# The first two gates of each FFN by eight products, with the differences of the normalised input made inside these steps

### What does this kernel compute?

```python
def swiglu(x, w_in, w_out):
    gate, up = jnp.split(x @ w_in, 2, axis=-1)      # w_in 1024 x 5632, w_out 2816 x 1024
    return (jax.nn.silu(gate) * up) @ w_out

def hybrid_layer(x, p, ...):
    x = x + 0.5 * swiglu(rms_norm(x, p['ffn1_norm']), p['ffn1_w_in'], p['ffn1_w_out'])
    ...
    x = x + merged @ p['w_out']
    x = x + 0.5 * swiglu(rms_norm(x, p['ffn2_norm']), p['ffn2_w_in'], p['ffn2_w_out'])
```

### What was edited?

Each FFN's first two gates (`WHOLE = 2`) are computed by eight plain products with `hh` and `hl`. The differences for the other nine gates are made in these two steps, two pairs of chunks in each, in the places between the tiles of the gate; the code that made them at the three older places is gone, and the update behind the mixers becomes a loop of two rounds. One place of the ring per FFN is skipped instead of three.

```diff
-SUMS_BEHIND = {3: (0,), 5: (1,), 7: (2, 3)}
+WHOLE = 2
...
-        units.append(("gate", s, 0))
+        units.append(("gate" if s >= WHOLE else "whole", s, 0))
...
-        if kind == "up" and s in (2, 5, 8):
+        if kind == "up" and s == 5:
             at += 1
...
-                            if s == 0 and x_ in NORM_BLOCK:
+                            if s == WHOLE and x_ in NORM_BLOCK:
                                 pe.wait_ge(t_ready, L * 16 + (8 * f + 2 * kk + NORM_BLOCK[x_] // 2 + 1))
...
-                    mov_h, mov_l = (hh, hl) if kind == "up" else (ah, al)
+                    mov_h, mov_l = (ah, al) if kind == "last" else (hh, hl)
...
# ScalarE, in the FFN
+                        if kind == "whole" and m % 2:
+                            if m == 3:
+                                moving_first(f, s, s % 3, L)
+                            act.wait_ge(freed[st.slot(2 * n + m // 2)], st.turn(2 * n + m // 2, L) + 1)
+                            buf = kept[:, 0:2, :] if m == 1 else tmp[5][:, 0:N]
+                            act.activation(buf, buf, ACT.Silu).then_inc(silu_ready, 1)
+                        elif kind == "whole":
+                            norm_sums(f, 2 * s + m // 2, L)
...
# ScalarE, last units and before the first FFN
-                                for kk in SUMS_BEHIND.get(c, ()):
-                                    norm_sums(L * 16 + 16, kk)
...
-            for kk in range(4):
-                norm_sums(0, kk)
...
# VectorE: the differences of one pair of chunks, now in one function
+            def norm_sums(f, kk, L):
+
+                ce, co = 2 * kk, 2 * kk + 1
+                ge, go = norm_gain(L, 16 * f + ce), norm_gain(L, 16 * f + co)
+                d, t12, t34 = tmp[4], tmp[2], tmp[3]
+                dve.tensor_tensor(d[:, 0:HF], x[:, ce, HF:N], x[:, ce, 0:HF], ALU.subtract)
+                dve.tensor_scalar(d[:, HF:N], x[:, ce, HF:N], ge, None, ALU.mult)
+                dve.drain()
+                dve.tensor_scalar(t12[:, 0:HF], d[:, 0:HF], ge, None, ALU.mult)
+                dve.scalar_tensor_tensor(out=t34[:, 0:HF], in0=x[:, co, HF:N], scalar=go, in1=d[:, HF:N], op0=ALU.mult, op1=ALU.subtract)
+                dve.drain()
+                dve.scalar_tensor_tensor(out=t12[:, HF:N], in0=x[:, co, HF:N], scalar=go, in1=t12[:, 0:HF], op0=ALU.mult, op1=ALU.subtract)\
                     .then_inc(t_raw, 1)
                 dve.drain()
+                dve.scalar_tensor_tensor(out=t34[:, HF:N], in0=x[:, co, 0:HF], scalar=go, in1=t12[:, HF:N], op0=ALU.mult, op1=ALU.subtract)\
                     .then_inc(t_raw, 1)
+                for half, raw in enumerate((t12, t34)):
+                    dve.wait_ge(t_hi, L * 16 + (8 * f + 2 * kk + half + 1))
+                    dve.tensor_tensor(tl[:, 2 * half:2 * half + 2, kk, :], two(raw[:, 0:N]), th[:, 2 * half:2 * half + 2, kk, :].bitcast(F32),
                                       ALU.subtract).then_inc(t_ready, 1)
...
+            def whole_tile(st, n, m, L):
+
+                if m % 2:
+                    k = 2 * n + m // 2
+                    wait_tile(st, k, L)
+                    buf = kept[:, 0:2, :] if m == 1 else two(tmp[5][:, 0:N])
+                    dve.tensor_tensor(buf, two(tmp[6][:, 0:N]), cols(st.slot(k)), ALU.mult).then_inc(freed[st.slot(k)], 1)
...
# VectorE, in the FFN, behind the weight splits of the tile
+                        elif kind == "whole" and m % 2 == 0:
+                            if m == 2:
+                                even_hidden(f, s, L)
+                            norm_sums(f, 2 * s + m // 2, L)
...
# VectorE, last units and before the first FFN
-                                for kk in SUMS_BEHIND.get(c, ()):
-                                    norm_sums(L, L * 16 + 16, 2 * kk, L + 1, 0)
-                                    norm_sums(L, L * 16 + 16, 2 * kk + 1, L + 1, 0)
...
-            for c in range(KD):
-                if c % 2 == 0:
-                    even_sums(c, gains[:, 0, c:c + 1])
-                else:
-                    odd_sums(c, gains[:, 0, c - 1:c], gains[:, 0, c:c + 1])
-                    norm_sums_lo(0, c // 2)
```

### What does the profiler show before the change?

How to read it: one execution, slowest core, us unless ns; L and a number is a source line. 1 busy time by engine, 2 the same in 40 slices (tenths; PEclk the granted TensorE clock), 3 DMA queues, 4 the chain that set the end, 5 groups by cost and what they waited for, 6 DMA issues and landing times.

```text
span 2948.6 us, 58981 instructions
## 1 busy us (share of the span) xinstructions
PE 2809.5 (95%) x20704; PEld 2714.1 (92%) x20704; DVE 2171.7 (74%) x3719; ACT 1341.7 (46%) x2409; POOL 113.8 (4%) x104
## 2 busy tenths in 40 slices
PE   5999999999999999999989999899999999999996
PEld 4999989998999999999889999898889999999996
DVE  5788778666655588788778888677665447888887
ACT  4444444555532344444444444335554223444444
POOL 1000002000000110000000000100000002000001
PEclk8999999999999999999989999999999999999997
DMA  2232223333222222222222222233332222222222
GB/s 90 85 102 72 80 80 98 94 89 91 80 86 85 88 72 87 94 82 84 73 73 87 79 94 87 62 97 90 89 109 78 76 82 88 82 90 77 93 83 68
DMA packets 299393, 250.23 MB, mean 85 GB/s; under 512 B 20899, under 2 KB 296563, under 8 KB 299175
## 3 DMA queue, kind: packets, MB, share of 16 engines
q1 hardware_dynamic: 297031, 242.44, 26.7%
q0 software_dynamic: 2144, 4.98, 0.5%
HBM read 240.04 MB, written 7.34 MB: 84 GB/s over the span
## 4 chain that ended last, share of the span: by engine, by line
PE 57%; DVE 16%; DVEq 9%; issue 9%; ACT 5%; SPq 1%; POOLq 1%; DMA 1%; ACTq 1%; POOL 0%
PE ps L611 31%; PE ps L659 15%; DVE wlo L1411 5%; DVEq L1397 4%; PE ps L696 4%; ACT whi L1024 2%; DVE wsum L1402 2%; DVEq L1449 1%; DVE bl L1421 1%; POOLq L1945 1%; DVE kept L1434 1%; DVEq L1515 1%; PE ps L824 1%; PE ps L762 1%; PE ps L763 1%
## 5 line engine op out<-in xcount | busy, mean ns | idle before, releaser
L1327 DVE TENSOR_TENSOR wlo<-wraw,whi 128x1024 fp32r<-128x1024 f32 (+1 forms) x188 | 223.4, 1189 | 317.0 <-ACT whi L988 316.2
L1411 DVE TENSOR_TENSOR wlo<-wraw,whi 128x512 fp32r<-128x512 f32 (+2 forms) x500 | 322.3, 650 | 154.8 <-ACT whi L1024 148.0
L988 ACT ACTIVATE whi<-wraw 128x1024 fp32r<-128x1024 f32 (+1 forms) x188 | 191.5, 1020 | 390.5 <-PE ps L611 379.5
L611 PE MATMUL ps<-hh,whi 128*128 128x288 f32 x1664 | 360.7, 298 | 0.0
L611 PE MATMUL ps<-hh,wlo 128*128 128x288 f32 x1664 | 356.6, 296 | 0.0
L611 PE MATMUL ps<-hl,whi 128*128 128x288 f32 x1664 | 356.3, 296 | 0.0
L1024 ACT ACTIVATE whi<-wraw 128x512 fp32r<-128x512 f32 (+2 forms) x500 | 281.0, 567 | 148.2 <-PE ps L659 93.9
L1024 ACT ACTIVATE whi<-wsum 128x384 fp32r<-128x384 f32 (+1 forms) x368 | 207.3, 573 | 255.2 <-DVE wsum L1402 198.8
L659 PE MATMUL ps<-bh,whi 128*128 128x288 f32 x1008 | 306.9, 305 | 16.7 <-DVE wlo L1411 11.6
L696 PE MATMUL ps<-hh,whi 128*128 128x288 f32 x1408 | 304.0, 298 | 10.0 <-DVE wlo L1327 5.3
L696 PE MATMUL ps<-hl,whi 128*128 128x288 f32 x1408 | 303.2, 297 | 0.0
(11 more groups left out here) (363 smaller groups left out, 6322.9 us busy)
## 6 DMA issues: line engine op xcount, KB each, us to landing
wraw<-in_ffn_w_in SPq DMA_DIRECT2D x88, 1024.0 KB
wraw<-in_ffn_w_out SPq DMA_DIRECT2D x48, 768.0 KB
wraw<-in_w_in SPq DMA_DIRECT2D x28, 1024.0 KB
wraw<-in_w_in SPq DMA_DIRECT2D x56, 512.0 KB
wraw<-in_w_branch SPq DMA_DIRECT2D x24, 512.0 KB
wraw<-in_w_out SPq DMA_DIRECT2D x9, 1024.0 KB
wraw<-in_ffn_w_out SPq DMA_DIRECT2D x16, 512.0 KB
kv<-in_cache_k SPq DMA_DIRECT2D x128, 64.0 KB, 1.9
```

The source lines that it names most:

```text
L611: last = pe.matmul(ps[slot][:, half, 0:HF], weights, rhs[:, k, half * HF:(half + 1) * HF], start=(start and c == 0 and n == 0), stop=(stop ...
L988: act.activation(split_tile(into, j, rowwise), raw_tile(slot, j, rowwise), ACT.Copy).then_inc(hi_ready, 1)
L1327: dve.tensor_tensor(split_tile(lo, j, rowwise), raw_tile(slot, j, rowwise), split_tile(hi, j, rowwise).bitcast(F32), ALU.subtract).then_in ...
L1411: ins = dve.tensor_tensor(ring(wlo, i), weights_of(st, i), ring(whi, i).bitcast(F32), ALU.subtract)
```

### How fast was the old version?

| what | value |
|---|---|
| median of 3 runs (lowest, highest) | 2952.47 us (2952.12, 2953.77) |
| the profiled execution | 2950.33 us, span 2948.6 us |
| TensorE matmul busy | 2809.5 us, 95% of the span, 20704 matmuls |
| VectorE busy | 2171.7 us, 74% |
| ScalarE busy | 1341.7 us, 46% |
| mean granted TensorE clock | 0.984 of full speed |
| DMA | 250.23 MB, mean 85 GB/s |

### What was expected?

TensorE was taken to bound the kernel. Gains of 20 us at the start, 12 between layers and 14 at the end, less 12.8 for matmuls and 4 for stalls, gave -29, or 2923 us, 8 times in 10 between 2911 and 2937.

### Did it help?

New time over old: 0.9834, so faster.

The changed kernel took 2902.17 us as the median of four runs (2900.45 to 2908.17), the kernel before 2952.30 us: a ratio of 0.9834, 95% interval 0.9817 to 0.9851, so 50 us faster.

A forecast was written before the change was run, and what follows sets the result against it.

The forecast's parts named there:

- TensorE bounds the kernel, and VectorE's order makes it wait: Mid-FFN TensorE is busy 19.43 of 20 us; differences made in VectorE's program order leave it nothing else to do.
- What the removal is worth: Taking the differences from their old places at the start, between layers and at the end: 46 us gained.
- Start: Four pairs of differences before the first gate: 17 us back, some 3 us more for low clock in nearby matmuls.
- Between the layers: Pair behind the sixth chunk delays the next FFN's first weights, two behind the eighth its first gate: together 12 us.
- End: Differences nobody reads, in the wait for the last x and ahead of the output copies: about 14 us gained.
- In front of the second FFN of a layer: Before a layer's second FFN the prediction expected nothing from moving the differences.
- What the change adds: In the first two gates of each of four FFNs: 12.8 us of matmuls and 4 us of stalls.
- The added matmuls: Two gates in each of four FFNs take 96 matmuls instead of 84: 96 more, 12.8 us.
- all on the path: Claim that the 96 added matmuls, two gates in each of four FFNs, lengthen the run by their full 12.8 us.
- Stalls from a crowded VectorE: In the two steps now carrying differences VectorE comes close to full: 4 us of stalls over the four FFNs.

### Why was the prediction right in direction and too small?

An FFN is 11 steps, each of an "up" unit and a "gate", with four "last" units at its end; the change computes the gates of steps 0 and 1 by eight products instead of seven and makes the differences of the input there. The forecast was a gain of 46 us from taking the differences out of their old places, less 16.8 us for what the change adds, 29 us in all; 50 us were measured.

**The main cause.** The kernel is faster because work that TensorE doesn't need yet no longer stands in VectorE's and ScalarE's program order ahead of work that TensorE is waiting for. With those differences taken out and nothing else changed, the kernel took 2894.5 us against 2950.8: 56 us. With only the two gates by eight products and the differences where they had been, it took 2952.6 us against the same 2950.8, 0.07% more (from 0.03% less to 0.16% more). The eight products are the price of a place for the differences, and not a gain.

**TensorE bounds the kernel, and VectorE's order makes it wait: right.** I had named three places: in front of the first FFN, between the layers, and at the end. All three waits shrank or went: 17.6 us to none, 5.3 to 2.0, 6.9 to none.

**What the removal is worth: forecast 46 us, measured 56.** By units of the kernel without the differences against the one before:

- Start: forecast 20 us. The first up unit went from 33.2 to 16.4 us and the first gate from 13.3 to 12.0, together 18.1.
- Between the layers: forecast 12, measured 19.6. This is the step of the removal that failed. I counted the pair of differences behind the update of the sixth chunk of x and the two pairs behind the eighth, and took nothing for the pair behind the fourth. That pair delays the weight splits of the last units themselves: TensorE waited 4.2 us there, in this FFN and again in the last one, in a row of the waits (10.5 us, four times) that the forecast left out. The three last units went from 26.1 to 20.5 us, the gap behind them from 5.3 to 2.1, the next up unit, with a wait of 7.8 us at its end, from 23.8 to 14.3, its gate from 13.3 to 12.0.
- End: forecast 14, measured 16.5. The last units gave 5.7 us, the wait for the last x 2.4, the stretch of final transposes and copies 8.4. Here too the pair behind the fourth chunk was missing in my sum.
- In front of the second FFN of a layer: forecast 0, measured 0.8 us in each of two.

**What the change adds: forecast 12.8 us for matmuls and 4 for stalls, measured 6 to 8 together.** By their ratios to the kernel before (0.9834 and 0.9828 against 0.9808) the changed kernel is 6 to 8 us above the one with seven products and no differences, with intervals that overlap.

**The added matmuls: forecast 12.8 us, measured about 2.** This is the term that was furthest off, and the step that failed is "all on the path". Eight products alone, with the differences where they had been, cost 1.8 us (0.9 us faster to 4.7 slower); with the differences gone in both kernels they cost 2.4 us (2896.9 against 2894.5). I took 12 matmuls more a gate at 0.133 us each, as if a gate of seven products ran without a wait. But such gates took 11.6 to 12.0 us where no long wait stood ahead, and not 84 x 0.133 = 11.2, while one of eight took 12.8 = 96 x 0.133. So the step from one to the other cost 7 to 8 us in the four FFNs, and not 12.8. The gates behind gained 3 to 5 us of it back. The gate of step 2 took 11.2 instead of 12.0 us, with the ring place ahead of its step skipped or not, so it gains from the eight products ahead of it; that it is the missing weight sums which let its splits come earlier is likely and was not tested by itself. The gate of step 8 gains from the ring place: putting the skip ahead of it back made it 0.3 to 0.6 us longer in each FFN. The diff's change of the skipped places had no term in my sum.

**Stalls from a crowded VectorE: forecast 4 us, right in size, but one step later than I thought.** In the second of the two steps that make the differences VectorE is busy at most 21.9 of 25.6 us, and TensorE waits neither there nor in the gate of the first. It waits in the gate of step 2, the first of seven products, whose splits come late (by 0.5 us in the first FFN): 2.9 us more in the four FFNs than without the differences.

The two errors have the same sign: 10 us of removal and 9 to 11 us of price, which with the forecast of 29 us makes 48 to 50 us; 50 were measured.

**What stays open.** The two traces of the changed kernel account for 41 and 42 us, since these executions took 2908 and 2909 us and the six without a profile 2900 to 2903. Against before, the traces lose 7.9 to 8.4 us in the last steps of the FFNs, where TensorE waits up to 4.9 us (first trace) or 6.7 us (second) for weight splits, 4.2 us before, and the mean granted clock is 0.74 (405 to 425 us of the first trace). The executions without a profile have a higher granted clock over the whole run (0.993 to 0.995 against 0.991), but where in the run they gain it is not recorded, and why the last steps got a lower clock than before was not shown.

### What carries over to other kernels?

When an in-order engine prepares operands for the one that bounds the kernel, ask of each piece not how long it takes but what stands behind it in program order, and move what is needed late behind what is needed now, even at the price of some work on the bounding engine. A row of the table of waits deserves a look at each place: the 61.2 us of one row here were a wait of 17.6 us at the start, one of 7.8 us behind the first layer, and shorter ones that the differences did not cause (38.3 us stay in that row with all differences gone). And price added work by what the old code really took in its stretch, waits included, not by its ideal.

### What did the runs show of the hardware?

A wait can cost TensorE more than its own length, because the clock that it is granted can fall in it. In the kernel before, by stretch: inside the first wait of 17.6 us, behind it, and then 0.4 us later on:

```profile
46.00:50.00 4.00, 0.00 (x0) 0.00 (x0) 3.62 (x8) 1.30 (x2) 0.00 (x0) 1.00 0.00 0
63.20:67.60 4.40, 4.40 (x18) 4.40 (x19) 4.18 (x7) 1.77 (x5) 0.00 (x0) 0.50 0.00 0
68.00:76.00 8.00, 8.00 (x62) 8.00 (x62) 5.21 (x10) 4.36 (x10) 0.00 (x0) 1.00 0.31 106
```

At the granted 0.50, which is 1.2 GHz of 2.4, 18 matmuls took 4.4 us, 0.24 us each; at 1.00 62 took 8.0 us, 0.13 each. TensorE had been idle from 45.6 us on, still at a granted 1.00 between 46 and 50 us, and came out of the wait at 0.50. The Trainium skill (TensorE: Matmul & The Clock Gate, Part 1) calls the throttled state the default, which activity releases; the trace agrees, 0.50 and then 1.00 in the two stretches of matmuls. In the 18 matmuls that is 18 x 0.11 = 2.0 us. I had put 3 us into the sum for it at the start alone and nothing between the layers, where the first gate also took 13.3 us before and 12.0 with the differences gone.

Not every wait brings the clock down. In front of the first up unit behind the first layer TensorE waits 2.0 us in the changed kernel and 2.1 us in the one with seven products and no differences; the unit then ran at a mean granted clock of 0.89 and took 15.4 us in the first, and at 1.00 and 14.3 us in the second.
